# A hybrid decoder trunk: the order of a few operations beside the DeltaNet scan, and semaphores zeroed by ranges

## What was changed

It zeroes runs of semaphores with one instruction each, on four engines. The last token tile of a stage is turned and split in two halves of its eight blocks. On GpSimd, `split(h, 2)` stands between the two spreads in heads 1 to 7. On VectorE, lane rows 5 and 6 stand behind the fourth state update, and tap 1 of the query convolution moves from step 4 to step 6, behind `near_back`. In head 7 ScalarE copies the second coupling product ahead of an eviction to `zc`. At the start and in head 0 several pieces change place.

```diff
     def clear():
-        engines = (nc.gpsimd, nc.sync, nc.scalar, nc.vector, nc.tensor)
-        for n, s in enumerate(made):
-            engines[n % len(engines)].sem_clear(s)
+        engines = (nc.sync, nc.gpsimd, nc.scalar, nc.vector)
+        numbers = sorted(s.num for s in made)
+        first = 0
+        runs = []
+        for n in range(1, len(numbers) + 1):
+            if n == len(numbers) or numbers[n] != numbers[n - 1] + 1:
+                runs.append(range(numbers[first], numbers[n - 1] + 1))
+                first = n
+        for n, run in enumerate(runs):
+            engines[n % len(engines)].sem_clear(run)
         nc.all_engine_barrier()
...
+def last_halved(n, count):
+
+    return (slice(0, KT // 2), slice(KT // 2, KT)) if n == count - 1 else (slice(0, KT),)
...
             def x_high(n):
-                act.wait_ge(s_turn, n + 1)
-                act.activation(x_hi[:, :, tokens(order[n])], turned[n % 2], ACT.Copy).then_inc(s_xhi, 1)
+                for piece, ks in enumerate(pieces(n)):
+                    act.wait_ge(s_turn, n + 1 + piece)
+                    act.activation(x_hi[:, ks, tokens(order[n])], turned[n % 2][:, ks, :], ACT.Copy) \
+                        .then_inc(s_xhi, 1)
... (x_low, the transposes, and the same three in the GLU, likewise)
# GpSimd, body(h)
                 spread(h, 0)
-                spread(h, 1)
                 if not peeled(h):
                     split(h, 2)
+                spread(h, 1)
                 coupling(h, 1)
# ScalarE
-                    beside = {0: lambda: high(h, 1),
+                    beside = {0: lambda: None if peeled(h) else high(h, 1),
...
-                evict(h, 2, 0)
+                if not final(h):
+                    evict(h, 2, 0)
                 m1_copies(h, 1)
+                if final(h):
+                    evict(h, 2, 0)
...
             decay_exps_of_gates()
+            high(0, 1)
             silu(kT, 1)
+            key_squares(0)
             decay_exps(0)
-            key_squares(0)
             key_deviation(0)
# VectorE, beside in scan(h)
-                              2: lambda: (near_halved(), near_rows(h, range(1, 7))),
-                              3: lambda: (near_rows(h, (7,)), near_joined(h, False)),
-                              4: lambda: (near_joined(h, True), conv_q(h, (1,))),
+                              2: lambda: (near_halved(), near_rows(h, range(1, 5))),
+                              3: lambda: (near_rows(h, (5, 6, 7)), near_joined(h, False)),
+                              4: lambda: near_joined(h, True),
                               5: lambda: near_back(h),
-                              6: lambda: conv_q(h, (2, 3))}
+                              6: lambda: conv_q(h, (1, 2, 3))}
                     if peeled(h):
-                        beside[0] = lambda: (coupling_matrix(h), conv_q(h, (1, 2, 3)))
-                        beside[4] = lambda: near_joined(h, True)
-                        del beside[6]
+                        beside[0] = lambda: (coupling_matrix(h), conv_q(h, (1,)))
+                        beside[6] = lambda: conv_q(h, (2, 3))
...
-                dve.wait_ge(s_cumTp, 1)
-                dve.tensor_copy(cumT[:, :], cumT_ps).then_inc(s_cumT, 1)
...
-            conv(kT, u[0], 1, halves(0, -1, 1), range(GDN_TAPS))
+            conv(kT, u[0], 1, halves(0, -1, 1), (0, 1))
+            dve.wait_ge(s_cumTp, 1)
+            dve.tensor_copy(cumT[:, :], cumT_ps).then_inc(s_cumT, 1)
+            conv(kT, u[0], 1, halves(0, -1, 1), (2, 3))
# TensorE, prepare(h)
                 if peeled(h):
-                    fill(h, *range(16, 24))
-                pe.wait_ge(s_first, 2 * h + 2)
+                    fill(h, *range(16, 20))
+                pe.wait_ge(s_first, 2 * h + 1)
                 pe.wait_ge(s_at, h + 1)
                 coupled(h, 0)
                 some(16)
                 if not peeled(h):
                     pe.wait_ge(s_oc, h)
+                pe.wait_ge(s_first, 2 * h + 2)
                 joined(h, 0)
...
                 coupled(h, 1)
-                some(20)
+                fill(h, 20)
                 joined(h, 1)
-                some(21, 22)
+                fill(h, 21, 22)
                 coupled(h, 2)
-                some(23)
+                fill(h, 23)
                 joined(h, 2)
```

More of the change, by code:

```diff
@@ L525, in x_high @@
                 return
-            act.wait_ge(s_turn, t + 1)
-            act.activation(x_hi[:, :, t * P:(t + 1) * P], turned[TURNED_IN[t]], ACT.Copy).then_inc(s_xhi, 1)
+            for piece, ks in enumerate(last_halved(t, NT)):
+                act.wait_ge(s_turn, t + 1 + piece)
+                act.activation(x_hi[:, ks, t * P:(t + 1) * P], turned[TURNED_IN[t]][:, ks, :], ACT.Copy) \
+                    .then_inc(s_xhi, 1)
         act.wait_ge(s_taps, 16)
@@ L769, in x_low @@
             at = slice(t * P, (t + 1) * P)
-            dve.wait_ge(s_xhi, t + 1)
-            dve.tensor_tensor(x_lo[:, :, at], turned[TURNED_IN[t]], plain32(x_hi[:, :, at]), ALU.subtract) \
-                .then_inc(s_free, 1)
+            for piece, ks in enumerate(last_halved(t, NT)):
+                dve.wait_ge(s_xhi, t + 1 + piece)
+                dve.tensor_tensor(x_lo[:, ks, at], turned[TURNED_IN[t]][:, ks, :], plain32(x_hi[:, ks, at]),
+                                  ALU.subtract).then_inc(s_free, 1)
         dve.wait_ge(s_taps, 16)
@@ L930, in turn @@
             source = acc[t] if t < NT // 2 else xs[t % 2]
-            for kt in range(KT):
-                last = pe.transpose(turned[TURNED_IN[t]][:, kt, :], source[:, kt * P:(kt + 1) * P], ident[:, :])
-            last.then_inc(s_turn, 1)
+            for ks in last_halved(t, NT):
+                for kt in range(ks.start, ks.stop):
+                    last = pe.transpose(turned[TURNED_IN[t]][:, kt, :], source[:, kt * P:(kt + 1) * P], ident[:, :])
+                last.then_inc(s_turn, 1)
         for p in range(PLAIN):
@@ L1212, in place, with pieces @@
         return order.index(t)
+    def pieces(n):
+        return last_halved(n, NT)
     class Sync:
@@ L1355, in x_low @@
                 x = tokens(order[n])
-                dve.wait_ge(s_xhi, n + 1)
-                dve.tensor_tensor(x_lo[:, :, x], turned[n % 2], x_hi[:, :, x].bitcast(F32),
-                                  ALU.subtract).then_inc(s_free, 1)
+                for piece, ks in enumerate(pieces(n)):
+                    dve.wait_ge(s_xhi, n + 1 + piece)
+                    dve.tensor_tensor(x_lo[:, ks, x], turned[n % 2][:, ks, :], x_hi[:, ks, x].bitcast(F32),
+                                      ALU.subtract).then_inc(s_free, 1)
             dve.wait_ge(s_kept, 2 * E)
@@ L1412, in turn @@
                     pe.wait_ge(s_free, n - 1)
-                for kt in range(KT):
-                    last = pe.transpose(turned[n % 2][:, kt, :], xs[n % 2][:, kt * P:(kt + 1) * P], ident[:, :])
-                last.then_inc(s_turn, 1)
+                for ks in pieces(n):
+                    for kt in range(ks.start, ks.stop):
+                        last = pe.transpose(turned[n % 2][:, kt, :], xs[n % 2][:, kt * P:(kt + 1) * P], ident[:, :])
+                    last.then_inc(s_turn, 1)
             pe.wait_ge(s_wlo, KT)
```

## What the kernel has to compute

```python
def gated_deltanet_mixer(h, w_in, conv_w, a_log, dt_bias, o_gain, w_out):
    p = h @ w_in
    qkv = jax.nn.silu(causal_depthwise_conv(p[..., :GDN_QKV], conv_w))      # 4 taps
    q, k, v = jnp.split(qkv.astype(jnp.float32), [GDN_QK, 2 * GDN_QK], axis=-1)
    ...
    q = l2_norm(heads_to_chunks(q, GDN_HEADS)) * (GDN_DK ** -0.5)
    k = l2_norm(heads_to_chunks(k, GDN_HEADS))
    ...
    o = chunks_to_heads(gated_delta_rule_chunked(q, k, v, gates_to_chunks(g), beta))
    o = rms_norm(o, o_gain) * jax.nn.silu(z.astype(jnp.float32).reshape(b, s, GDN_HEADS, GDN_DV))
    return o.reshape(b, s, GDN_V).astype(h.dtype) @ w_out

# gated_delta_rule_chunked, for each head:
    a = jnp.where(strict, jnp.einsum('bhnid,bhnjd->bhnij', kb, k) * decay, 0.0)
    sol = lax.linalg.triangular_solve(a + eye, rhs, left_side=True, lower=True)
    ...
    def step(state, inp):
        v_new = u_c - jnp.einsum('bhcd,bhde->bhce', w_c, state)
        o = jnp.einsum('bhcd,bhde->bhce', qd_c, state) + jnp.einsum('bhij,bhje->bhie', qk_c, v_new)
        state = state * cd_c[..., None, None] + jnp.einsum('bhcd,bhce->bhde', kd_c, v_new)
        return state, o
```

## Baseline

| what | us |
|---|---|
| time, median of 3 runs (2688.31 to 2689.46) | 2688.33 |
| time of the profiled execution | 2685.92 |
| span of the profiled execution | 2683.9 |
| TensorE (PE) busy | 2599.2 (97%) |
| VectorE (DVE) / ScalarE (ACT) / GpSimd (POOL) busy | 1636.2 / 1115.2 / 1179.1 |
| PE idle between stages, put down to the barrier (L64) | 5.6, 4.9, 3.9, 1.1 |
| PE idle before the join (L2402) on ACT's copies (L1868), in head 7 | 2.6 |
| PE busy in 20 to 60 / 60 to 100, at a granted clock of 0.96 | 37.5 / 32.9 of 40 |
| PE busy in 180 to 240, granted clock 1.00 | 58.65 of 60 |

### Profiler output for the unedited kernel

One profiled execution on the slowest core, in us unless ns is written; L12 is line 12 of the kernel. 1 busy time (PEld: TensorE's weight loads), 2 busy tenths in 40 slices (PEclk: granted clock), 3 DMA queues, 4 the chain that ended last, 5 costly groups with the idle time before them and its releaser, 6 DMA issues. The chain is left out here.

```text
span 2683.9 us, 34327 instructions
## 1 busy us (share of the span) xinstructions
PE 2599.2 (97%) x12821; PEld 2156.9 (80%) x12821; DVE 1636.2 (61%) x1740; ACT 1115.2 (42%) x1645; POOL 1179.1 (44%) x721
## 2 busy tenths in 40 slices
PE   6999999999989999999999999999989999999998
PEld 5788888888778888888888688888878888888887
DVE  5677666676168666665455658557448666665454
ACT  6445545544443443433244334434533443433242
POOL 3444333434404778784443111111413877774442
PEclk9999999999999999999999999999999999999999
DMA  3111011111432222225554111012522222234553
GB/s 120 35 38 47 31 39 47 42 36 42 124 114 101 79 85 79 87 80 168 174 175 135 61 36 48 23 55 69 160 87 78 87 71 94 71 105 154 169 189 113
DMA packets 84541, 238.07 MB, mean 89 GB/s; under 512 B 8928, under 2 KB 22816, under 8 KB 84416
## 3 DMA queue, kind: packets, MB, share of 16 engines
q1 hardware_dynamic: 84416, 236.39, 26.6%
HBM read 189.66 MB, written 46.69 MB: 88 GB/s over the span
## 5 line engine op out<-in xcount | busy, mean ns | idle before, releaser
L391 POOL TENSOR_TENSOR f_wlo<-f_raw,f_whi 128x512 fp32r<-128x512 f32 (+1 forms) x210 | 426.5, 2032 | 499.4 <-ACT f_whi L432 499.4
L703 DVE TENSOR_TENSOR f_hlo<-f_hraw,f_hhi 128x512 fp32r<-128x512 f32 x88 | 182.1, 2075 | 200.9 <-ACT f_hhi L490 200.9
L432 ACT ACTIVATE f_whi<-f_raw 128x512 fp32r<-128x512 f32 (+1 forms) x210 | 171.9, 834 | 274.5 <-PE f_value L75 252.7
L391 POOL TENSOR_TENSOR f_wlo<-f_sums,f_whi 128x512 fp32r<-128x512 f32 x144 | 188.2, 1317 | 39.8 <-ACT f_whi L432 39.8
L432 ACT ACTIVATE f_whi<-f_sums 128x512 fp32r<-128x512 f32 x144 | 90.3, 627 | 270.7 <-POOL f_sums L397 270.7
L73 PE MATMUL f_value<-x_hi,f_whi 128*128 128x512 f32 x416 | 162.6, 391 | 1.6 <-POOL f_wlo L391 1.6
L74 PE MATMUL f_value<-x_lo,f_whi 128*128 128x512 f32 x416 | 162.6, 391 | 0.0
L75 PE MATMUL f_value<-x_hi,f_wlo 128*128 128x512 f32 x416 | 162.5, 391 | 0.0
L73 PE MATMUL f_part<-f_whi,f_hhi 128*128 128x512 f32 x352 | 137.9, 392 | 0.0
L75 PE MATMUL f_part<-f_whi,f_hlo 128*128 128x512 f32 x352 | 137.5, 391 | 0.0
L74 PE MATMUL f_part<-f_wlo,f_hhi 128*128 128x512 f32 x352 | 137.1, 389 | 0.0
(11 more groups left out here) (539 smaller groups left out, 7652.2 us busy)
## 6 DMA issues: line engine op xcount, KB each, us to landing
f_raw<-in_ffn_w_up SPq DMA_DIRECT2D x88, 512.0 KB, 3.6
f_raw<-in_ffn_w_down SPq DMA_DIRECT2D x88, 512.0 KB, 3.6
hidden<-f_hid SPq DMA_DIRECT2D x44, 512.0 KB, 2.8
f_hraw<-hidden SPq DMA_DIRECT2D x88, 256.0 KB, 3.9
g_raw_first<-in_gdn_w_in SPq DMA_DIRECT2D x16, 512.0 KB, 3.6
g_raw<-in_gdn_w_in SPq DMA_DIRECT2D x16, 512.0 KB, 4.2
f_xt<-x_mid SPq DMA_DIRECT2D x16, 512.0 KB, 4.8
l_raw_first<-in_gla_w_in SPq DMA_DIRECT2D x12, 512.0 KB, 3.6
```

The source lines that it names most:

```text
L391: pool.tensor_tensor(part_of(w_lo, k), source, part_of(w_hi, k).bitcast(F32), ALU.subtract) \
L432: act.activation(part_of(w_hi, k), source, ACT.Copy).then_inc(s_hi, 1)
L703: dve.tensor_tensor(h_lo[d % FFN_SLOTS][:, :], h_raw[d % HIDDEN_RAWS][:, :], plain32(h_hi[d % FFN_SLOTS][:, :]), ALU.subtract).then_inc(s_ ...
```

## Forecast, written ahead of the run

The prediction took TensorE, 97% busy, to bound the kernel, so only its waits could change. Its sum was 2688.3 - 2.8 - 2.7 - 2.6 - 5 + 9 = 2684 us, 8 times in 10 between 2669 and 2695.

## Measured

Run time went up by 0.68%.

| | before | changed |
|---|---|---|
| time, median | 2688.61 us (2688.31 to 2689.46, 4 runs) | 2706.77 us (2704.42 to 2709.30, 4 runs) |
| ratio, 95% interval | | 1.0068 (1.0056 to 1.0080) |
| time / span of the profiled execution | 2685.92 / 2683.9 us | 2709.30 / 2707.6 us |
| TensorE busy | 2599.2 us | 2615.9 us |
| mean granted clock | 0.991 | 0.985 |

The change makes the kernel 18 us slower. TensorE runs the same 12821 matmuls, and is busy 17 us longer with them: part of the loss is idle time, and part is a lower clock.

What follows compares the result with a forecast made beforehand.

Steps and rivals of the forecast that it cites:

- +1.3 a pass, +9 in all: In the seven passes with a scan, TensorE joins at about 247.5 instead of 246.2: 1.3 us lost a pass, 9 in all.
- a side case: In every pass the join's wait grows to 3 us, TensorE's clock falls, passes lose 3 us each: about 2696 us.
- -2.6: In head 7 the copies no longer stand behind an eviction that waits for a store: 2.6 us won.
- the second weight is split early ... -5 together: At the start: early split ends a 3.9 us wait, keys earlier, fills cover joins, decay columns later; 5 us won together.
- -2.8: Clears in PE's queue at five stage ends took 3.2 us; a few remain, so 2.8 us won.
- -2.7: Halving the last tile's turn starts each engine half an operation earlier, about 0.9 us at three stage ends: 2.7 us won.
- GpSimd's order wins: In seven passes with a scan, waits on the split weight (6.2 us) and state update (3.7) go away, 1.4 us a pass.

## Looking back

### Why the prediction was wrong

The forecast was 2684 us, between 2669 and 2695, and the kernel took 2706.8: 18.2 us slower than before. **The main cause is one moved instruction.** In the passes with a scan, tap 1 of the query convolution went from step 4, where GpSimd was idle, to step 6, where GpSimd's two spreads and a weight split run. With that tap alone put back, the changed kernel took 2677.4 us, 29.4 less; moved alone in the kernel before, it cost 18.5 us (2708.0). In the changed kernel it makes TensorE wait 2.9 us ahead of the first join of each of these passes, and the clock falls behind that wait.

- **Right: how the wait comes about, and nearly its size.** The prediction said that VectorE's taps and GpSimd's operations take turns, that the last tap would end 7.2 us after the first spread, and that ScalarE's coupling copies and TensorE's join hang on it, and it held a wait of 3 us possible. The trace shows 7.27 us and a wait of 2.93. It forecast that the join would start 1.3 us later in the pass; in the pass of head 2 it starts 1.6 later (30.63 us behind GpSimd's copy of the near blocks instead of 29.02). With the copies 2.5 us later than 244.7, at 247.2, and the join at 247.5, the forecast had 0.3 us between the two; the trace has 0.64.
- **Wrong: what a pass costs for it (the step "+1.3 a pass, +9 in all").** Six passes grew from 79.3 to 83.05 us each, by 3.7 (about 26 us for seven, where 9 were forecast). The step counted idle time alone, and left the clock to a side case with 3 us a pass and 2696 us in all. Behind the wait of 2.93 us the granted clock was 0.50, the level of 1.2 GHz, and the join's 32 matmuls took 6.46 us in two passes and 5.1 to 5.3 in the other five, instead of 3.57: 2.1 us on average in six passes, which with the 1.6 of idle time make the 3.7. With one projection unit (1.4 us) moved into the wait, it was 1.6 us long, the clock stayed at 1.00, and the kernel took 2688.8 us, 18 less than the changed one. The kernel before could have told this: in head 7 a join has a wait of 2.62 us, which the prediction counted at its length ("-2.6"), and behind it the clock was 0.52 for 3.5 us (the number ahead of the last two):

```profile
657.90:661.40 3.50, 3.47 (x16) 3.47 (x17) 1.72 (x3) 3.30 (x4) 2.70 (x2) 0.52 0.57 231
```

The section "HAM oscillation — how this bites in real kernels" of the Trainium skill's page "TensorE: Matmul & The Clock Gate" describes such a cost for a loop that waits for a DMA in each round: it is paid in each round and not once. Here the wait is for another engine, and the trace of the changed kernel agrees, with slow matmuls behind the wait in every pass.

- **Wrong in sign: the start ("the second weight is split early ... -5 together").** GpSimd's copy of the near blocks, which comes once a head, came 13.2 us late in head 1, where 5 us were to be won. ScalarE's high part of the weight was moved ahead of the key's activation, but its load was issued only at 52.7 us, behind the decay columns, and landed at 57.4; the key, ready at 53.1, waited for it until 59.8, and TensorE stood 5.6 us. With that one high part put back, the kernel took 2702.2 us, 4.6 less. With the tap and everything of the start and head 0 put back, it took 2666.1 us, against 2677.4 with the tap alone put back, so this part cost 11.3. Of the rest, the trace has TensorE waiting 4.8 us for the first spread, ahead of which four projection units fewer now stand, and 2.9 for the join, both followed by the low clock (0.63 and 0.69 in the windows from 90 to 110 us); these were not tried one by one.
- **Right in direction, too small: stage ends and head 7 ("-2.8", "-2.7", "-2.6").** From that copy in head 7 to the end the changed kernel won 11.7 us, although a pass with a slow join lies in that stretch. The waits at three stage ends fell from 5.6, 4.9 and 3.9 us to 2.7, 2.3 and 2.5. After the one that fell from 3.9 to 2.5, the 16 small products that follow took 3.7 us instead of 6.1 (0.39 to 0.40 us for one, where most of before showed 0.63): here the clock paid back. The 2.6 us wait of head 7 is gone, with its slow join.
- **Right: GpSimd's order wins.** The weight's low part between the spreads, done alone, took the kernel to 2682.9 us, 5.6 under the one before (by the interval, 2.2 to 7.3).

The sum as the runs have it, one step put back after the other: +29.4 for the tap, +11.3 for the start and head 0, and -22.5 for everything else (2666.1 against 2688.6) make the +18.2. The tap's share depends on what stands beside it: 29.4 us here, 18.5 alone in the kernel before, where the wait was 2.0 us and the clock fell behind it in two of the passes of heads 1 to 6. What in the -22.5 belongs to the clears and what to the halved tiles was not separated.

### What to carry to other kernels

Before an elementwise operation with two SBUF inputs is moved on VectorE, look at what GpSimd does in the new place: the price is not its own 1.3 us but up to one whole GpSimd operation for each turn, and it lands on whatever ScalarE and TensorE do next. Price a wait of TensorE of 2 to 3 us in a loop at its length plus the slow matmuls behind it (here 1.5 to 2.9 us where they came), and look for a place in the profile where such a wait already stands, to read both. Moving a consumer ahead in its queue only helps if its load was issued in time; read the load's issue and landing, not only the wait that is to go.

### What the runs showed of the hardware

- Idle time and clock do not map one to one. Ahead of the first join of heads 1 to 7, a wait of 1.55 to 1.57 us left the clock at 1.00 seven times out of seven. One of 1.99 or 2.01 was followed by slow matmuls in two of six passes of one kernel. One of 2.9 was followed by them in all seven passes of the changed kernel, and in six of seven of the kernel with head 0's second weight split late again: in the seventh, a wait of 2.93 us left the clock at 1.00, and the join took 3.67 us.
- Zeroing a run of semaphores with one instruction took 39 to 152 ns on SyncE, 82 to 123 on ScalarE and 67 to 594 on GpSimd (median 107), 11 instructions in all. Before, there were 296 single ones, with medians from 29 ns on SyncE to 56 on TensorE's queue. From the end of the last low part of the DeltaNet stage to the GLU's first matmul were 3.26 us before and 1.20 after.
